# A new order of the work up to the prompt's key tiles in a two-layer encoder step on eight cores

### What is the reference?

```python
def ada_modulation(c, w, b):
    m = jax.nn.silu(c) @ w + b
    return jnp.split(m, 6, axis=-1)
...
def modulated_norm(x, g, shift, scale):
    return rmsnorm(x, g) * (1 + scale[:, None, :]) + shift[:, None, :]
...
    a = h @ w_in
    cq, ckv, kr = jnp.split(a, [Q_LORA_RANK, Q_LORA_RANK + KV_LORA_RANK], axis=-1)
    cq = rmsnorm(cq, g_qa)
    ckv = rmsnorm(ckv, g_kva)
    q = (cq @ w_q_up).reshape(B, T, N_HEADS, QK_NOPE_DIM + QK_ROPE_DIM)
    qn = rmsnorm(q[..., :QK_NOPE_DIM], g_qn)
    qr = rope(rmsnorm(q[..., QK_NOPE_DIM:], g_qr), pos)
    kr = rope(rmsnorm(kr, g_kr), pos)
...
def mla_keys(ckv, w_uk, g_kn):
    return rmsnorm(jnp.einsum('bkl,lhd->bkhd', ckv, w_uk), g_kn)
```

### What was edited?

The cached key tiles 6 and 7 (`KN_LAST`) are no longer projected ahead of the conditioning's transposes. Tile 6 is split: one half of its columns stands between the eighth product and the transposes, the other half behind them. Tile 7 stands behind slot 1, in banks 4 and 5. The first product stands behind tile 3, and two more behind tiles 4 and 5. The first loads are smaller: the first half of `w_uk` in two transfers of 256 KB, and the first cached key tile alone (128 KB), from ScalarE's queue. The statistics matmul of the late frames moves from ahead of slot 2's projection to behind slot 3's, and the late frames' norm on VectorE from slots 1 and 2 to slots 3 and 4. The products of the later pieces start in slot 3, one slot later, so that the last one falls into the attention. The own frames' query projection stands in slot 4 (before: 2), the sample frames' in slot 6 (before: 5); norm and rotation both stand in the slot behind, and the transposes in slots 6 and 8 (before: 5 and 8). Three small constants are loaded later, and four pieces are issued ahead of the wait for tile 7.

```diff
-ADA_SLOT0 = 2
+ADA_SLOT0 = 3
 ADA_PRODUCTS = {ADA_SLOT0 + _n: KT + _n for _n in range(ADA_ATT - KT)}
 ADA_END = {ADA_SLOT0 + KT * _g: _g for _g in range(1, ADA_ATT // KT)}
...
-Q_PROJECT, Q_TRANSPOSE = {2: 0, 5: 1}, {5: 0, 8: 1}
-Q_NORM, Q_ROTATE = {3: 0, 6: 1}, {4: 0, 7: 1}
+Q_PROJECT, Q_TRANSPOSE = {4: 0, 6: 1}, {6: 0, 8: 1}
+Q_NORM, Q_ROTATE = {5: 0, 7: 1}, {5: 0, 7: 1}
+KN_LAST = PT - 1
...
     def kn_banks(u):
 
-        return 2 * (u % 2) if u < PT else 2 * ((u + 1) % 2)
+        return 4 if u == KN_LAST else 2 if u == KN_LAST - 1 else 2 * (u % 2) if u < PT else 2 * ((u + 1) % 2)
...
-            sp.dma_start(w_uk[:, :, 0:512], io["w_uk"][:, :, 0:512]).then_inc(w_uk_in[0], 16)
-            sp.dma_start(cacheT_0[:, :, 0:2 * P], io["cacheT"][:, :, 0:2 * P]).then_inc(cacheT_0_in[0], 16)
-            sp.dma_start(w_uk[:, :, 512:], io["w_uk"][:, :, 512:]).then_inc(w_uk_in[1], 16)
-            sp.dma_start(cacheT_0[:, :, 2 * P:], io["cacheT"][:, :, 2 * P:]).then_inc(cacheT_0_in[1], 16)
+            for k in range(LT):
+                sp.dma_start(w_uk[:, k, 0:512], io["w_uk"][:, k, 0:512]).then_inc(w_uk_in[k], 16)
+            sp.dma_start(w_uk[:, :, 512:], io["w_uk"][:, :, 512:]).then_inc(w_uk_in[2], 16)
+            sp.dma_start(cacheT_0[:, :, P:], io["cacheT"][:, :, P:]).then_inc(cacheT_0_in[1], 16)
...
-                             (g_qr[:], io["g_qr"].partition_broadcast(P)), (g_v[:], io["g_v"]),
-                             (blocks_bf[:], io["blocks_bf"]), (mask[:], io["mask"])):
-                sp.dma_start(dst, src).then_inc(const_in, 16)
+                             (g_qr[:], io["g_qr"].partition_broadcast(P))):
+                sp.dma_start(dst, src).then_inc(gains_in, 16)
             sp.dma_start(w_q[:], io["w_q"]).then_inc(w_q_in, 16)
-
-            sp.wait_ge(kn_raw, PT)
             sp.wait_ge(c_ready, 2)
             sp.dma_start(c_dram.rearrange("(p n) -> p n", p=P), c_cols[:].rearrange("p k v -> p (k v)")).then_inc(c_out, 16)
-            for n in range(KT, KT + 2):
+            for n in range(KT, KT + 4):
                 piece(n)
+            sp.wait_ge(kn_raw, PT)
             sp.dma_start(w_ukT[:], io["w_ukT"]).then_inc(w_ukT_in, 16)
-            for n in range(KT + 2, PIECES_BEFORE_KN):
+            for n in range(KT + 4, PIECES_BEFORE_KN):
                 piece(n)
+            for dst, src in ((g_v[:], io["g_v"]), (blocks_bf[:], io["blocks_bf"]), (mask[:], io["mask"])):
+                sp.dma_start(dst, src).then_inc(const_in, 16)
...
+            act.dma_start(cacheT_0[:, :, 0:P], io["cacheT"][:, :, 0:P]).then_inc(cacheT_0_in[0], 16)
...
-            kn_squares(7)
+            kn_squares(KN_LAST - 1)
             act.wait_ge(xn_ready, KT)
...
+            for k in range(KT):
+
+                if k == 3:
+                    lat_squares(0)
...
+            lat_squares(1)
+            kn_squares(KN_LAST)
+
+            for i in range(2, len(LAT)):
+                lat_squares(i)
+                if i == 3:
+                    roots(1)
                 if i == 2:
-                    roots(1)
-                if i >= 1:
-                    lat_squares(i)
-                if i >= 1:
-                    latT_copy(i - 1)
+                    latT_copy(0)
+                latT_copy(i - 1)
...
             dve.wait_ge(rstd_ready, 1)
             for k in range(KT):
                 dve.tensor_tensor(xall[:, k, OWN:LATE], xall[:, k, OWN:LATE], rstd_all[:, OWN:LATE], ALU.mult).then_inc(xn_ready, 1)
-                if k == 3:
-                    kn_sums(6)
...
-            kn_sums(7)
-            dve.wait_ge(lat_const_in, 16 * 3)
+            kn_sums(KN_LAST - 1)
             for k in range(KT):
                 sum_squares(1, k)
-                if k == FIRST_LATENTS:
+                if k == 5:
+                    dve.wait_ge(lat_const_in, 16 * 3)
                     lat_norm(0)
+            kn_sums(KN_LAST)
+            lat_norm(1)
...
-            for i in range(len(LAT)):
+            for i in range(2, len(LAT)):
                 ada_slot(i)
-                if i >= 1:
-                    lat_norm(i)
-                if 1 <= i <= 2:
-                    late_norm(i - 1)
+                lat_norm(i)
+                if 3 <= i <= 4:
+                    late_norm(i - 3)
                 if i == 2:
-                    dve.wait_ge(const_in, 16 * 6)
+                    dve.wait_ge(gains_in, 16 * 3)
                     step.run(dve.tensor_tensor(gg[:], gg[:], g_kn[:], ALU.mult))
...
                 if 2 <= u < PT:
-                    pe.wait_ge(kn_sq, u - 1)
+                    pe.wait_ge(kn_sq, u if u == KN_LAST - 1 else u - 1)
...
+                if u == KN_LAST:
+                    pe.wait_ge(root_ready, 1)
...
-            for u in range(PT):
+            for u in range(KN_LAST - 1):
                 kn_project(u)
+                if u == 3:
+                    pe.wait_ge(c_ready, 1)
+                if 3 <= u <= 5:
+                    ada_products(u - 3)
                 if u == 4:
                     pe.wait_ge(const_set, 1)
                     pe.wait_ge(xsq_used, KT)
@@ -1407,24 +1434,25 @@
                         cols = slice(512 * c, min(512 * c + 512, LATE))
                         mm = pe.matmul(psum[:, 4 + c, 0:cols.stop - cols.start], ones[:], sum_all[:, cols], start=True, stop=True)
                     mm.then_inc(sum_raw, 1)
-                    pe.wait_ge(c_ready, 1)
-                if u in (5, 6):
-                    ada_products(2 * (u - 5))
-                    ada_products(2 * (u - 5) + 1)
-                if u == 6:
-                    for k in range(4, KT):
-                        ada_products(k)
-                    pe.wait_ge(c_in, 16 * 4)
-                    ada_transpose(0)
+            for k in range(3, KT):
+                ada_products(k)
+            kn_project(KN_LAST - 1, halves=(0,))
+            pe.wait_ge(c_in, 16 * 4)
+            ada_transpose(0)
+            kn_project(KN_LAST - 1, halves=(1,))
             for i in range(len(LAT)):
                 ada_begin(i)
+                lat_project(i)
+                if i == 1:
+                    kn_project(KN_LAST)
+                if i == 3:
+
+                    pe.wait_ge(xsq_used, 2 * KT)
+                    pe.wait_ge(latT_out, 2)
+                    pe.matmul(psum[:, 5, 0:TOK - LATE], ones[:], sum_all[:, LATE:], start=True, stop=True).then_inc(sum_raw, 1)
                 if i == 2:
-
-                    pe.wait_ge(xsq_used, 2 * KT)
-                    pe.wait_ge(root_ready, 1)
-                    pe.matmul(psum[:, 5, 0:TOK - LATE], ones[:], sum_all[:, LATE:], start=True, stop=True).then_inc(sum_raw, 1)
-                lat_project(i)
-                if i >= 1:
+                    lat_transpose(0)
+                if i >= 2:
                     lat_transpose(i - 1)
                 if i in Q_TRANSPOSE:
                     q_transpose(Q_TRANSPOSE[i])
@@ -1456,10 +1484,11 @@
             mask_parts(1, [(1, 0)])
             keys_part(2, 0)
             keys_part(1, 1)
-            ada_begin(HEAD_SLOT0)
             probs_transpose(0)
+            ada_slot(HEAD_SLOT0)
             keys_part(2, 1)
             values(0)
+            ada_begin(HEAD_SLOT0 + 1)
             probs_transpose(1)
             for a in range(3, H, 2):
                 scores_free(a)
```

More of the change, by code:

```diff
@@ L98 @@
 LATE_TILE = 2 + 3
-FIRST_LATENTS = 4
 LAT = [(TS, P, 0), (0, TS, PT)] + [(TS + P * t, P, t) for t in range(1, PT)]
@@ L217, in build_program @@
     junk_k = at("junk_k", [P, 2, D], O)
+    junk_first = at("junk_first", [P, 2, A_W], O)
     qr, qr_cos, qr_sin = (at(n, [P, H * DR], O + 2048 * i) for i, n in enumerate(("qr", "qr_cos", "qr_sin")))
@@ L272, in build_program @@
     x_in, x_late_in = ([sem(f"{n}{k}") for k in range(KT)] for n in ("x_in", "x_late_in"))
-    w_in_in, w_uk_in, cacheT_0_in = ([sem(f"{n}_in{i}") for i in range(2)] for n in ("w_in", "w_uk", "cacheT_0"))
+    w_in_in, cacheT_0_in = ([sem(f"{n}_in{i}") for i in range(2)] for n in ("w_in", "cacheT_0"))
+    w_uk_in = [sem(f"w_uk_in{i}") for i in range(3)]
+    gains_in = sem("gains_in")
     w_q_in, w_ukT_in = sem("w_q_in"), sem("w_ukT_in")
@@ L341, in kn_banks, with kn_junk, lat_bank @@
     def kn_banks(u):
-        return 2 * (u % 2) if u < PT else 2 * ((u + 1) % 2)
+        return 4 if u == KN_LAST else 2 if u == KN_LAST - 1 else 2 * (u % 2) if u < PT else 2 * ((u + 1) % 2)
     def rk_cols(r):
         return slice(4 * P * r, min(4 * P * (r + 1), KEYS))
+    def kn_junk(u):
+        return junk_k[:, 0, :] if u == KN_LAST else (junk_k if u < PT else junk)[:, u % 2, :]
+    def lat_bank(i):
+        return i % 2
     def kn_rows(u):
@@ L474, in key_norm @@
                 inverse_root(rs_k[0:r, u, :], ss_k[0:r, u, :], [r, H]).then_inc(kn_rs, 1)
-            for u in range(PT):
+            for u in range(KN_LAST):
                 key_norm(u)
             for i in range(len(LAT) + 1):
+                if i == 2:
```

(66 more changed lines are left out.)

### What did one profiled run look like?

The page is one execution under the profiler, slowest core; times in us unless marked ns, Lnnn a source line. Parts: engine busy times, 40 slices in busy tenths (PEclk is TensorE's granted clock), DMA queues, the critical chain, the costliest instruction groups (busy, mean ns, idle before and its releaser), DMA issues.

```text
span 606.9 us, 9605 instructions; the slowest of 8 cores (597.0 to 606.9 us)
## 1 busy us (share of the span) xinstructions
PE 574.9 (95%) x3861; PEld 466.8 (77%) x3861; DVE 311.9 (51%) x703; ACT 163.5 (27%) x407; POOL 54.9 (9%) x75
## 2 busy tenths in 40 slices
PE   3987969998999999999999999999999999999998
PEld 1423435464445567799999999999999999999997
DVE  0671483653344578898877757712244478420000
ACT  1623621222332443323232310002443232320000
POOL 0560112132223100000000000000000000000000
PEclk9996979999999999999999999999999999999999
DMA  7999897528744674469999999996999959998000
GB/s 181 326 332 280 259 335 254 188 91 264 294 166 152 215 305 155 157 215 302 335 338 337 334 343 326 339 354 212 332 337 330 327 190 313 333 342 314 11 11 11
DMA packets 30108, 155.33 MB, mean 256 GB/s; under 512 B 6304, under 2 KB 9264, under 8 KB 12656
## 3 DMA queue, kind: packets, MB, share of 16 engines
q1 hardware_dynamic: 29488, 154.58, 75.7%
q10 hardware_dynamic: 576, 0.14, 0.1%
HBM read 153.86 MB, written 0.85 MB: 255 GB/s over the span
## 4 chain that ended last, share of the span: by engine, by line
PE 78%; DMA 5%; DVE 5%; SPq 5%; POOL 2%; ACT 2%; issue 1%; DVEq 0%
PE psum L1374 52%; PE psum L1243 7%; PE psum L1347 5%; DMA ring<-in_pieces 4%; SPq L404 3%; PE psum L1193 2%; PE psum L1117 2%; PE psum L1303 2%; DMA w_uk<-in_w_uk 2%; PE psum L1330 1%; SPq L408 1%; PE psum L1258 1%; POOL rs_q L465 1%; PE psum L1314 1%; POOL rs_k L465 1%
## 5 line engine op out<-in xcount | busy, mean ns | idle before, releaser
L772 DVE CUSTOM_DVE_ANT_0 row_junk<-ring,c_rows,ada_b 128x1024 bf16<-128x1024 f32 x64 | 80.4, 1279 | 0.0
L911 DVE SCALAR_TENSOR_TENSOR x<-psum,mod,x 128x128 f32<-128x128 f32 x64 | 15.7, 287 | 102.6 <-PE psum L1374 102.6
L622 ACT ACTIVATE relu<-scaled 128x128 f32<-128x128 f32 (+1 forms) x128 | 38.2, 347 | 86.7 <-DVE scaled L936 85.0
L936 DVE TENSOR_TENSOR scaled<-psum,rs_own 128x146 f32<-128x146 f32 x80 | 24.8, 309 | 58.3 <-PE psum L1374 57.8
L1374 PE MATMUL psum<-hT,ring 128*128 128x146 f32 x416 | 54.5, 288 | 0.0
L1374 PEld LDWEIGHTS psum<-hT,ring 128*128 128x128 f32 x416 | 52.7, 189 | 0.2
L1374 PE MATMUL psum<-hid,ring 128*128 128x144 f32 x384 | 48.0, 286 | 0.0
L1374 PEld LDWEIGHTS psum<-hid,ring 128*128 128x128 f32 x384 | 47.4, 190 | 0.0
L1243 PE MATMUL psum<-w_uk,cacheT 128*128 128x512 f32 x64 | 33.2, 673 | 9.1 <-DMA cacheT<-in_cacheT 8.7
L1158 PE MATMUL psum<-w_in,xall 128*128 128x320 f32 (+1 forms) x144 | 40.9, 436 | 0.0
L1158 PEld LDWEIGHTS psum<-w_in,xall 128*128 128x128 f32 (+1 forms) x144 | 25.2, 179 | 15.0 <-issue 5.8
(11 more groups left out here) (246 smaller groups left out, 989.6 us busy)
## 6 DMA issues: line engine op xcount, KB each, us to landing
ring<-in_pieces SPq DMA_DIRECT2D x52, 1024.0 KB, 15.8
ring<-in_ada_rows SPq DMA_DIRECT2D x16, 1024.0 KB, 6.8
wide_cache<-in_pieces SPq DMA_DIRECT2D x6, 1024.0 KB, 16.1
wide_keys<-in_pieces SPq DMA_DIRECT2D x6, 1024.0 KB, 18.3
wide_cqT<-in_pieces SPq DMA_DIRECT2D x6, 1024.0 KB, 16.8
wide_ckv_tok<-in_pieces SPq DMA_DIRECT2D x6, 1024.0 KB, 17.6
wide_junk<-in_pieces SPq DMA_DIRECT2D x6, 1024.0 KB, 19.3
wide_ckvT<-in_pieces SPq DMA_DIRECT2D x6, 1024.0 KB, 18.1
```

The lines of the kernel that those rows point to most:

```text
L622: ins = act.activation(out[:, c0:c1], t[:, c0:c1], func, bias=t[:, OWN + v:OWN + v + 1])
L772: dve.tensor_tensor_reduce(row_junk[:, n % 2, :], homes[HOME[PIECES + i]][:, half * D:(half + 1) * D], c_rows[:, :, v], 1.0, ada_b[:, bloc ...
L911: ins = dve.scalar_tensor_tensor(x[:, m, c0:c1], bank_of(g)[:, c0:c1], per_k(gate, m, v), x[:, m, c0:c1], ALU.mult, ALU.add)
L936: dve.tensor_tensor(scaled[:, u % 2, :], bank_of(g, WIDTH), rs_own[:], ALU.mult).then_inc(chunk_free, 1)
```

### How fast was the old version?

| | value |
|---|---|
| time, median of 3 runs (range) | 606.14 us (605.0 to 609.65) |
| the profiled execution: time, span of its slowest core (0) | 608.81 us, 606.9 us |
| spans of the eight cores | 597.0 to 606.9 us |
| TensorE busy (matmuls) | 574.9 us, 95% |
| TensorE busy from 0 to 220 us, and its idle time there | 191.89 us, 28.1 us |
| granted clock of TensorE, 48 to 60 us and 78 to 90 us | 0.60, 0.79 |
| DMA share and rate, 78 to 90 us | 1.00, 340 GB/s |
| TensorE's waits for a conditioning piece, up to 160 us | 10.0 us in 4 waits |
| TensorE's wait for the first cached keys | 8.7 us |
| one VectorE normalisation of a latent tile in the chain of waits (111.92 to 113.38 us) | 1.46 us |

### What was predicted before the run?

It took TensorE to bound the kernel, hardly idle after 220 us, so early gains or losses stay. Gains of 10 us against costs of 11 us gave +1 us, trimmed to zero: 605.5 us, range 598 to 611.

### Did it help?

New time over old: 1.0294, so slower.

The changed kernel is slower: 625.66 us, median of 4 runs, against 607.31 us for the kernel before, a ratio of 1.0294 (95% interval 1.0235 to 1.0352). In some executions, whatever the kernel, the cores of one die run at a lower clock and the time is longer; the ratios here leave such executions out, and where only one other is left, no ratio is given. The profiled execution took 626.11 us; the spans of its cores run from 606.2 to 624.5 us, while those of before lay between 597.0 and 606.9 us.

A forecast was written before the change was run, and what follows sets the result against it.

The forecast's parts named there:

- the price of the queries' waits: Ahead of both query transposes: waits of 0.55 and 1.15 us grow to about 4 and 5 us, a cost of 7 us.
- the eighth conditioning product: Early in the kernel: it waits for its piece at 49.18 us, so smaller first transfers only move idle time about.
- the 5.3 us wait for the ninth piece: Ahead of the ninth conditioning product: the wait goes, since slot 3's projection (4.5 us) and cached tile 7 fill it.
- about 1.8 us of low clock behind it: Behind the ninth piece's wait: a gain, half of the product's 1.94 us and a tenth of the query projection's 9.10 us.
- the cached tile moved behind the eighth product: Tile 6, which ran in time idle anyway: costs 3.7 us there, more if the clock is low.
- Gains of 10 us: Sum of the ninth piece's wait, the low clock behind it and three smaller waits, all expected to go.
- three of 1.3, 0.9 and 0.8 us: Waits at the statistics matmul, the first latent transposes and the copy of the conditioning rows, all expected to go.
- the good case: VectorE answers the queries faster, the clock stays up and all gains stand: 598 us; faster by over 1% given 0.3.
- The other side: Strongest way to a faster kernel: VectorE, without late frames' norm or latent tile between, answers queries in 12 us; 598 us.
- The trim: Last step of the sum: +1 us set to zero, since the queries' norm and rotation now follow each other directly.

### Why was the prediction wrong?

The prediction said 605.5 us, within 598 to 611 us; measured were 625.66 us, 2.9% slower than before. Most steps held on the chip. The one that failed is the price of the queries' waits: they were counted as idle time alone, and the main loss was the half clock that lasted behind the second of them. A second loss, a load that came late, had no term at all.

**What held.** The prediction had the eighth conditioning product at 49.18 us unmoved: 49.53 us. It had the 5.3 us wait for the ninth piece gone, with about 1.8 us of low clock behind it: there was no wait, the product took 1.06 instead of 1.94 us and the query projection 7.99 instead of 9.10 us, 2.0 us. It put the cached tile moved behind the eighth product at 3.7 us, more at a low clock: 4.6 us in its two halves. Gains of 10 us less 3.7 us should leave TensorE about 6 us ahead; slot 5's projection began 7.5 us earlier (102.53 against 109.98 us), of which about 1.0 us is a conditioning product that the new order has one slot later. Two small waits that the prediction didn't have came in, 1.2 us ahead of the sample frames' latent transposes and 1.0 us ahead of slot 5's projection for the late frames' norm, in place of three of 1.3, 0.9 and 0.8 us that it had go. And it had the waits ahead of the query transposes grow to about 4 and 5 us, as two slots of TensorE's work stand against a chain of four engines that two slots don't cover: 3.66 and 5.48 us. This is the chain of waits of the changed kernel ahead of the second transposes (start, length, what; from the end of TensorE's query projection at 123.7 us):

```profile
124.32 0.59 ACT q_tok L572
...
126.91 0.69 DVE ss_q L836
...
128.03 2.92 POOL rs_q L476
...
131.34 0.72 POOL rs_lat L476
...
133.55 0.59 DVE q_tok L846
...
139.06 0.69 DVE qr L861
```

Squares on ScalarE, sums on VectorE, an inverse root of 2.9 us on GpSimd, and the norm and rotation on VectorE from 133.6 to 139.8 us, behind one tile of latents: 16.1 us, while TensorE had 10.7 us of work (123.6 to 134.3 us).

**What failed.** "So the waits of 0.55 and 1.15 us grow to about 4 and 5 us: 7 us." That is the prediction's term for the two waits ahead of the query transposes. They did grow by 7.4 us. But the prediction charged them as idle time alone. The main cause of the measured loss is what the second wait did to the clock: TensorE stood idle for 5.5 us, its granted clock went from 1.00 to 0.50 (of the two levels 2.4 and 1.2 GHz to the lower), and on five of eight cores it stayed there for over 20 us of gapless work. On the slowest core the work from 140.36 to 164.21 us took 23.85 us, and the same work 13.5 us in the kernel before: 10.3 us, more than both waits together took (9.1 us).

With matmuls of no use put into the two waits, and nothing else changed, the clock stayed at 1.00 on all cores and the ratio to before fell from 1.0294 to 1.0058. So 2.4% of the 2.9%, some 14 us, hung on TensorE's idleness and not on the time that it lost by it. Of those 14 us, 10.3 us are seen on the slowest core between 140 and 164 us and 1.6 us behind the first wait and in the transposes behind the second; the rest isn't split up. That the queries' new slots bring this about was shown from both sides: alone, on the kernel before, they gave 1.0357, and with the query work (and the late frames' norm, which it needs) back in its old slots, in the changed kernel, the ratio was 1.0004 and the clock 1.00 from 100 to 165 us on all cores. The Trainium skill, "TensorE: Matmul & The Clock Gate", Part 1 (The HAM clock gate), says that a monitor of TensorE's activity gates its clock and that an idle stretch takes it back to half rate. By that rule, the trace agrees: 0.50 behind the wait of 5.48 us, 1.00 with the wait filled.

The prediction had this effect in hand and used it on one side only. It counted 1.8 us of clock as a gain where the old 5.3 us wait went, and nothing as a loss where a new wait of equal length came, and it named "the clock stays up" only as part of the good case. Even the old rate, 1.8 us for such a wait, would have been too little. The price depends on how long the low clock lasts, and with eight cores the slowest one sets the time.

**What was left out.** The prediction had no term for the last conditioning product's new place in the attention. The load of `c_rows`, the row vector of the conditioning that VectorE needs in the attention, stands behind it in SyncE's queue and was issued at 224.9 instead of 202.9 us. VectorE waited up to 5.7 us, and TensorE up to 3.5 us with low clock behind it, on three cores. On the slowest core that made 6.4 us, 3.5 us of wait and 2.9 us of low clock. With the query work back in its old slots the kernel took 1.0004 of before, and with that load one piece earlier as well 0.9888. So the late load costs 1.2% there, and the rest of the new order is worth 1.1%. On the changed kernel itself, the earlier load brought no difference that the runs could measure (1.0304, 1.0107 to 1.05).

**The sum, as the runs give it.** The new order of cached tiles, conditioning and loads: -1.1%. The late `c_rows`: +1.2%. The queries' new slots: +2.9%, of which 2.4% is gone when TensorE is kept busy in their waits. These parts don't add up as times: with the waits filled the added 7.4 us of them (1.2%) are still spent, and only 0.5% is left of the 2.9%. How much of that is lead that the late load would have taken anyway, no run splits. The idea behind the rest was sound; the queries' slots and the late load hid it.

**The other side.** As its strongest way to a faster kernel the prediction had VectorE answer the queries in 12 us, freed of other work. From the end of the query projection to the transposes it took 15.4 us for the own frames and 16.1 us for the sample frames.

**The trim.** The prediction's costs and gains gave +1 us. The last step, "+1 us, which I trim to zero since the norm and rotation now follow each other directly", had no row behind it. The sample frames' chain of 16.1 us was within 0.1 us of the 17.6 us of before less one normalisation of 1.5 us.

### What carries over to other kernels?

A wait on TensorE can cost twice: its own length, and the work behind it at half clock. Where a change makes a wait of several microseconds in a stretch that ran at full clock, take the work of the next 20 to 30 us at twice its time as the bad case, and let the slowest of the cores decide. Before moving a stage closer to its consumer, add up the chain over all engines and set it against TensorE's work in between; if that work is short, a few matmuls of no use can keep the clock up; here they filled waits that were there anyway, and the kernel got 2.4% faster. And when a product moves to a later place, look at what stands behind its ring home in the issuing queue: a load of something else can be the one that comes late.

### What did the runs show of the hardware?

- After the same wait of 5.5 us, in the same program and the same execution, the low clock lasted about 4 us beyond the wait on three cores and over 20 us on five, all of it spent at work without a gap. With `c_rows` loaded earlier, in another execution, it was seven cores of eight; with the queries' slots alone on the kernel before, three of eight, for 29 us. On core 3 the first half of the stay lay over matmuls with 16 columns on one side, from 142 to 153 us, but the cores with a short stay ran the same ones. After the first wait, of 3.66 us, the same core 3 was back at 1.00 by 122 us, 5 us after the wait's end. What decides between the short and the long stay wasn't isolated by any run, and stays open.
- A wait of 3.66 us was enough for a short fall on six cores: on core 3 a product took 1.94 us at 118.96 us and 1.07 us at 128.43 us. On cores 0 and 5 of the same execution the clock stayed at 1.00 behind the same wait.
- Ten matmul calls of no use in waits of 3.7 and 5.5 us, 0.9 us each, kept the clock at 1.00 on all eight cores from 100 to 165 us.
